# Five places in a two-block fp32 kernel: when rows are spread, loaded and multiplied around the stage borders

## What was changed

Roots' spread, at both norms with raw tiles (feed-forward, and keys and values): the sums over features move one step earlier on TensorE; the four small stores of the roots are divided between the queues of SyncE and ScalarE; VectorE turns the rows of roots ahead of its sums for the shift, not behind them; VectorE's two weight splits move behind the third row. First attention pair: the order of the halves becomes query, rotary, key; the low halves are made in turn with the last normalised keys; TensorE waits for the latter only before its first transposes. Decay rows: the first two loads of every group are issued before the waits for the stored inputs and the activated convolution. Kept projection: the first half of the kept group is loaded while the last tile is still at work, and the last tile's output stands between the second and the third of four steps of the first two output units, which run as a pair. Last down projection: its first two units run as a pair, ordered so that what needs the last low half comes last.

```diff
-HALVES = [("kr", 0)] + [(kind, pair) for pair in range(MH // 2) for kind in ("q", "k", "r")]
+HALVES = [("kr", 0)] + [(kind, pair) for pair in range(MH // 2) for kind in ("q", "r", "k")]
...
@@ -673,17 +677,16 @@
             def token_rows(n):
 
                 sp.wait_ge(g_turn, TURNS + n + 1)
-                for q in range(4):
-                    dst = bass.AP(scr_n.tensor, scr_n.offset + 32 * q, [[P, TT], [1, 32]])
-                    sp.dma_start(dst, g_turned[32 * q:32 * q + TT, 0, :]).then_inc(g_store, 16)
+                for q in range(2):
+                    sp.dma_start(token_place(q), g_turned[32 * q:32 * q + TT, 0, :]).then_inc(g_store, 16)
                 sp.wait_ge(g_store, 16 * (STORES + 4 * (n + 1)))
                 sp.dma_start(n_rs[:, :], scr_n[0:1, :].broadcast_to([P, T])).then_inc(g_land, 16)
 
             for t, up in ((0, 0), (0, 1), (1, 0), (1, 1)):
                 if (t, up) == (1, 0):
+                    token_rows(0)
                     sp.wait_ge(c_inv, INVERSES + 1)
                 gate_up(0, t, up)
-            token_rows(0)
...
+                tile_decays(i, 0)
+                tile_decays(i, 1)
                 for b in range(2):
                     sp.wait_ge(x_stored[b], 32 * (i + 1))
-                sp.wait_ge(cv_act, 6 * (i + 1))
+                sp.wait_ge(cv_act, 6 * i + 5)
                 for j in range(TT):
-                    if j == 0:
-                        tile_decays(i, 0)
-                    if j + 1 < TT:
+                    if j == 1:
+                        sp.wait_ge(cv_act, 6 * (i + 1))
+                    if 0 < j < TT - 1:
                         tile_decays(i, j + 1)
+                    if i == NG - 1 and j == TT - 1:
+                        sp.wait_ge(ss_y, TT * i + j - 1)
+                        kept_back(0, 2)
...
-            n = m_unit(NG - 1) + 6 + 3
-            sp.wait_ge(unit_done[n % 2], n // 2 + 1)
-            for f in range(4):
-                for part, tile in ((0, hH), (1, hL)):
-                    sp.dma_start(tile[:, f, :].bitcast(F32), scr_y[part][f, :, :]).then_inc(y_back[f // 2], 16)
+            kept_back(2, 4)
             out_panels(KEPT, (2, 3))
             out_panels(NG - 1, range(4))
...
                     if (i, c0) == (0, 0):
+                        token_rows(1)
                         sp.wait_ge(c_inv, INVERSES + 2 + NG + 1)
-            token_rows(1)
...
-                if n < 3:
-                    tile_spread(7 + n, 3 + n)
+                if n != 2:
+                    at_ = min(n, 2)
+                    tile_spread(7 + at_, 3 + at_)
             cr.next(HEAD_UNITS)
             pe.wait_ge(unit_free[(uc.n - 1) % 2], (uc.n + 1) // 2)
             pe.wait_ge(unit_free[uc.n % 2], uc.n // 2)
-            pe.wait_ge(h_app, 6)
-            pe.wait_ge(kr_landed, 64)
-            pe.wait_ge(qr_landed, 256)
...
-                (_, qh, ql), (_, kh, kl), (_, rh, rl) = (halves(3 * pair + 1 + n) for n in range(3))
+                (_, qh, ql), (_, rh, rl), (_, kh, kl) = (halves(3 * pair + 1 + n) for n in range(3))
...
                         pe.wait_ge(mla_ev[1], 2 * (k - 1) + half + 1)
+                    else:
+                        pe.wait_ge(h_app, 6)
...
-            paired(hr(), after={3: all_row_sums, 6: shift_sums}, over=True)
+            paired(hr(), after={2: all_row_sums, 6: shift_sums}, over=True)
...
+            def last_down():
+                both = fa.next(2)
+                wp, u0 = panel_ready(), unit_open()
+                p1, n1 = uc.at(1)
+                pair = ((u0, 0), (p1, P))
+
+                def part(up, c0, k, half, w, side, first=False, final=False):
+                    w0 = k * 512 + c0
+                    return mm(PU[:, up, half, :], w[:, wp, w0:w0 + P], side[:, k, half * 512:(half + 1) * 512],
+                              start=first, stop=final)
+
+                pe.wait_ge(f_act, both - 1)
+                for up, c0 in pair:
+                    if up == p1:
+                        pe.wait_ge(unit_free[p1], n1)
+                    for half in range(2):
+                        part(up, c0, 0, half, w_hi_t, f_hi, first=True)
+                        part(up, c0, 0, half, w_hi_t, f_lo)
+                        part(up, c0, 0, half, w_lo_t, f_hi)
+                pe.wait_ge(f_hi_s, both)
+                for up, c0 in pair:
+                    for half in range(2):
+                        part(up, c0, 1, half, w_hi_t, f_hi)
+                        part(up, c0, 1, half, w_lo_t, f_hi)
+                pe.wait_ge(f_act, both)
+                for up, c0 in pair:
+                    for half in range(2):
+                        last = part(up, c0, 1, half, w_hi_t, f_lo, final=True)
+                    last.then_inc(unit_done[up], 1)
+                uc.n += 2
+                for c in range(2):
+                    if c:
+                        wp = panel_ready()
+                    for u in range(4 * c or 2, 4 * c + 4):
+                        feat_unit(wp, u % 4 * P, P, 2, f_hi, f_lo, panel_last=u % 4 == 3)
...
-            down()
+            last_down()
...
+            def halves_kept(wp, mid):
+
+                up = unit_open()
+                for k in range(KD):
+                    for half in range(2):
+                        last = three(up, P, wp, k, half, k == 0, k == KD - 1)
+                    if k == KD // 2 - 1:
+                        mid()
+                pc.n += 1
+                unit_close(last)
+
+            def kept_out(mid, after):
+
+                wp, u0 = panel_ready(), unit_open()
+                p1, n1 = uc.at(1)
+                pair = ((u0, 0), (p1, P))
+                for k in range(4):
+                    if k % 2 == 0:
+                        pe.wait_ge(y_back[k // 2], 64)
+                    if k == 2:
+                        mid()
+                    for up, c0 in pair:
+                        if k == 0 and up == p1:
+                            pe.wait_ge(unit_free[p1], n1)
+                        w0 = k * 256 + c0
+                        for half in range(2):
+                            cols = slice(half * 512, (half + 1) * 512)
+                            mm(PU[:, up, half, :], w_hi_t[:, wp, w0:w0 + P], hH[:, k, cols], start=k == 0, stop=False)
+                            mm(PU[:, up, half, :], w_hi_t[:, wp, w0:w0 + P], hL[:, k, cols], start=False, stop=False)
+                            last = mm(PU[:, up, half, :], w_lo_t[:, wp, w0:w0 + P], hH[:, k, cols], start=False, stop=k == 3)
+                        if k == 3:
+                            last.then_inc(unit_done[up], 1)
+                pc.n += 1
+                uc.n += 2
+                for c in range(1, 4):
+                    wp = panel_ready()
+                    for u in range(2):
+                        feat_unit(wp, u * P, P, 4, hH, hL, panel_last=u == 1)
+                        if 2 * c + u in after:
+                            after[2 * c + u]()
...
-                    feat_unit(panel_ready(), 0, P, KD, hH, hL, mid=mid)
+                    if i == NG - 1 and f == 3:
+                        halves_kept(panel_ready(), mid)
+                    else:
+                        feat_unit(panel_ready(), 0, P, KD, hH, hL, mid=mid)
                     if late:
                         ssd_scores(i, 1)
                     ssd_out(i, 2 * f)
-            ssd_out(NG - 1, TT - 1)
-            group_out(KEPT, {3: lambda: group_sums(NG - 1), 4: lambda: group_spread(NG - 1)})
+            kept_out(lambda: ssd_out(NG - 1, TT - 1),
+                     {3: lambda: group_sums(NG - 1), 4: lambda: group_spread(NG - 1)})
...
+            def token_rows(n):
+
+                act.wait_ge(g_turn, TURNS + n + 1)
+                for q in range(2, 4):
+                    act.dma_start(token_place(q), g_turned[32 * q:32 * q + TT, 0, :]).then_inc(g_store, 16)
...
+                    square(KD - 1, *uc.at(-1))
                 raw_high(k, coef[:, 1, :], uc.at(k - KD))
-            square(KD - 1, *uc.at(-1))
             adds.next(KD - 1)
             root_columns(n_rt[:, 0:TT]).then_inc(c_root, 1)
             cr.next()
+            token_rows(0)
...
+                    if i == 0 and j == 5:
+                        decay_tables()
...
-            head_applied(8, 4)
-            head_applied(9, 5)
-            for n in range(4):
-                low(n)
+            for n in range(2):
+                low(2 * n)
+                low(2 * n + 1)
+                head_applied(8 + n, 4 + n)
...
+            token_rows(0)
             shift_rows(m("sh2", 0, 8), panels)
-            token_rows(0)
             ve.wait_ge(g_land, 16 * (LANDS + 1))
             row_scaled(0, coef[:, 1, :], n_rs[:, :])
             for k in range(KD):
                 if k < KD - 1:
                     row_scaled(k + 1, coef[:, 1, :], n_rs[:, :])
+                if k == 3:
+                    split()
                 row_low(k, m("sh2", 0, 8))
```

(54 more changed lines are left out.)

## The program it belongs to

```python
# first block
h = ada_norm(x, norm1_g[l], sh1, sc1)
# neighbourhood attention, latent attention and a short convolution, then
x = x + g1 * (mixed @ w_out[l])
h2 = ada_norm(x, norm2_g[l], sh2, sc2)
gt, up = jnp.split(h2 @ w_gu[l], 2, axis=-1)
x = x + g2 * ((jax.nn.silu(gt) * up) @ w_down[l])
# latent attention, per block of 128 queries
s = jnp.einsum('bqhd,bkhd->bhqk', qn, k_nope) + jnp.einsum('bqhr,bkr->bhqk', qr, k_r)
p = jax.nn.softmax(s.astype(jnp.float32) * scale, axis=-1)
# second block, mamba mixer: 4 groups, 8 chunks of 128 tokens
scores = jnp.einsum('btgn,bsgn->btsg', cc, bc)[..., None] * jnp.exp(seg)
yg = yg * lax.rsqrt(jnp.mean(yg * yg, axis=-1, keepdims=True) + EPS)
x = x + gate[:, None, :] * (y @ out_w)
# then keys and values, stick-breaking attention
hk = _modulate(x, kv_norm_g, kv_shift, kv_scale)
kv = hk @ kv_w
```

## Where the time went without the edit

| what | before |
|---|---|
| median of 3 runs (lowest to highest) | 3036.65 us (3031.62 to 3044.41) |
| profiled execution, its own time | 3039.33 us |
| profiled execution, span | 3037.3 us |
| granted TensorE clock, mean | 0.978 |
| busy, TensorE matmuls | 2895.0 us (95%) |
| busy, TensorE weight loads | 2289.4 us (75%) |
| busy, VectorE | 1839.5 us (61%) |
| busy, ScalarE | 1042.6 us (34%) |
| busy, GpSimd | 461.3 us (15%) |
| chain that ended last | PE 86%, DVE 7%, ACT 3%, issue 2%, DMA 2% |

### Profiler output for the unedited kernel

One profiled execution on the slowest core, in us unless ns is written; L12 is line 12 of the kernel. 1 busy time (PEld: TensorE's weight loads), 2 busy tenths in 40 slices (PEclk: granted clock), 3 DMA queues, 4 the chain that ended last, 5 costly groups with the idle time before them and its releaser, 6 DMA issues.

```text
span 3037.3 us, 40383 instructions
## 1 busy us (share of the span) xinstructions
PE 2895.0 (95%) x16384; PEld 2289.4 (75%) x16384; DVE 1839.5 (61%) x2043; ACT 1042.6 (34%) x1344; POOL 461.3 (15%) x502
## 2 busy tenths in 40 slices
PE   4998999999899999999898999999899999999989
PEld 4886567778788888888777888878677886666667
DVE  6557638753645555443586748577757246776783
ACT  4124446643311111111243424234423124444452
POOL 3002010001111111100102112021212002232340
PEclk7999989999999999999899999999999999999999
DMA  6454011101333333321124233153521331212121
GB/s 236 144 157 105 6 29 30 30 22 42 97 118 104 104 114 110 120 71 49 30 66 132 77 97 105 63 146 125 157 79 49 108 104 32 70 36 70 36 77 63
DMA packets 248826, 258.65 MB, mean 85 GB/s; under 512 B 15167, under 2 KB 209392, under 8 KB 248672
## 3 DMA queue, kind: packets, MB, share of 16 engines
q1 hardware_dynamic: 224384, 179.84, 19.3%
q0 software_dynamic: 18768, 59.06, 6.5%
q10 hardware_dynamic: 5520, 17.57, 1.5%
HBM read 223.41 MB, written 30.65 MB: 84 GB/s over the span
## 4 chain that ended last, share of the span: by engine, by line
PE 86%; DVE 7%; ACT 3%; issue 2%; DMA 2%; SPq 1%; DVEq 0%; ACTq 0%
PE PU L1060 17%; PE PU L1062 17%; PE PU L1061 17%; PE PM L1768 2%; PE PU L1746 2%; PE PM L1788 2%; PE PM L1756 2%; PE PU L1074 2%; PE PU L1436 2%; PE PU L1075 2%; PE PU L1076 2%; PE PM L1790 2%; PE PM L1789 2%; PE PU L1358 2%; PE PM L1448 1%
## 5 line engine op out<-in xcount | busy, mean ns | idle before, releaser
L1060 PE MATMUL PU<-hH,w_hi_t 128*128 128x512 f32 x1840 | 729.3, 396 | 4.4 <-DMA hL<-kept_group_low 2.7
L1062 PE MATMUL PU<-hH,w_lo_t 128*128 128x512 f32 x1840 | 720.6, 392 | 0.0
L1061 PE MATMUL PU<-hL,w_hi_t 128*128 128x512 f32 x1840 | 720.3, 391 | 0.0
L1060 PEld LDWEIGHTS PU<-hH,w_hi_t 128*128 128x128 f32 x1840 | 346.9, 189 | 78.9 <-DMA hL<-kept_group_low 3.1
L1062 PEld LDWEIGHTS PU<-hH,w_lo_t 128*128 128x128 f32 x1840 | 346.4, 188 | 75.2
L1061 PEld LDWEIGHTS PU<-hL,w_hi_t 128*128 128x128 f32 x1840 | 346.9, 189 | 71.5
L2586 DVE TENSOR_TENSOR w_lo_t<-w_raw,w_hi_t 128x1024 fp32r<-128x1024 f32 x181 | 235.6, 1302 | 268.2 <-ACT w_hi_t L1900 254.7
L1900 ACT ACTIVATE w_hi_t<-w_raw 128x1024 fp32r<-128x1024 f32 x167 | 174.6, 1046 | 445.2 <-PE PU L1062 338.2
L3137 DVE SCALAR_TENSOR_TENSOR xT<-PU,mod,xT 128x1024 f32<-128x1024 f32 x120 | 154.0, 1283 | 176.8 <-PE PU L1062 176.8
L1015 POOL TENSOR_SCALAR_AFFINE_SELECT s_keep<-s_keep 128x128 f32<-128x128 f32 x128 | 114.0, 907 | 484.1 <-ACT s_keep L2474 483.5
L3458 DVE TENSOR_TENSOR_SCAN s_keep<-s_keep,zero 128x128 f32<-128x128 f32 (+7 forms) x128 | 180.6, 1411 | 4.6 <-POOL s_keep L1015 4.6
(11 more groups left out here) (496 smaller groups left out, 5051.1 us busy)
## 6 DMA issues: line engine op xcount, KB each, us to landing
ada_w<-in_ada_w_dram POOLq DMA_DIRECT2D x64, 384.0 KB, 4.0
w_raw<-in_w_gu_dram SPq DMA_DIRECT2D x44, 512.0 KB, 3.7
w_raw<-in_m_in_w_dram SPq DMA_DIRECT2D x40, 512.0 KB, 3.9
ada_w<-in_w_ada_dram POOLq DMA_DIRECT2D x32, 512.0 KB, 4.5
seg<-decay_sums SPq DMA_DIRECT2D x32, 512.0 KB, 4.2
w_raw<-in_w_down_dram SPq DMA_DIRECT2D x22, 512.0 KB, 3.2
w_raw<-in_w_in_dram SPq DMA_DIRECT2D x17, 512.0 KB, 3.7
ada_w<-in_w_ada_dram SPq DMA_DIRECT2D x16, 512.0 KB, 16.0
```

The costliest lines, as they stand in the source:

```text
L1060: mm(PU[0:width, up, half, :], whi, aH[:, k, cols], start=k == 0, stop=False)
L1061: mm(PU[0:width, up, half, :], whi, aL[:, k, cols], start=False, stop=False)
L1062: last = mm(PU[0:width, up, half, :], wlo, aH[:, k, cols], start=False, stop=k == kt - 1)
```

## Expected

TensorE was taken to bound the kernel, its matmuls filling 95% of the span. From 3036.65 us, 22 us of gaps and 3 us of clock gave about 3012, put at 3013 us for other waits, 8 times in 10 between 2999 and 3030.

## Timing with the edit

Run time went down by 1.7%.

The changed kernel takes 2987.41 us (median of 4 runs, 2986.41 to 2990.71), the kernel before 3040.39 us in the runs beside it (3031.62 to 3044.41). The ratio is 0.9832, with a 95% interval of 0.9814 to 0.985: 53 us less by the medians. The profiled executions span 2985.5 and 3037.3 us, 51.8 us apart.

A forecast was written before the change was run, and what follows sets the result against it.

The forecast's parts named there:

- The decay rows: Around the first decay rows: a 3.92 us load on the chain can run early, giving back 4 of 8.85 us idle.
- The clock: Three windows granted 0.89, 0.84 and 0.91 lose about 5 us each; shorter gaps give back 3 us over all.
- The kept projection: Around the border to the kept projection: TensorE is idle 7.2 us, of which 5 us go.
- The two norms: At the two norms with raw tiles: TensorE waits 14.1 us for a weight split; 8 us go.
- The last down pair and the attention pair: Waits for low halves: 3 of 3.7 us go at the last down projection, 2 of 3.4 at the first attention pair.
- The rival: Early loads and reordered splits stall VectorE or ScalarE, weight panels are delayed: about 3045 us; slower by over 0.5%: chance 0.04.

## Afterwards

### Why the prediction fell short

The direction was right, and so was what bounds the kernel: forecast were 24 us less (3013 us, 2999 to 3030), measured are 53 us less (2987.41 us). The cause of the measured gain is that TensorE, 95% busy, lost idle time at seven borders, 33.7 of 33.9 us in all, and that its 16384 matmuls then took 17.9 us less because more of them ran at 2.4 GHz instead of 1.2 GHz. The largest single part is the early decay rows: put in alone they made the kernel 21.0 us faster, beside 11.4 us for the kept projection, 10.1 us for the roots' spread and 6.9 us for the attention pair with the last down pair. The prediction failed at two terms: the gaps at the decay rows, for which it gave 4 us and the profiles show 12.7 (8.59 and 4.15 us at two borders), and the clock, for which it gave 3 us and the profiles show 17.9. Its other gaps, 18 us together, came to 21 us.

Term by term (where a gain is told as a lead, it is how much earlier the same matmuls start in one profile than in the other):

- **The decay rows, forecast 4 us: of the gaps, this term failed most.** It priced one load of 3.92 us on the chain at the first group and said that other work stays in line there. With the early loads and ScalarE's earlier decay tables 0.26 of 8.85 us idle was left at that border. The early loads alone took the waits of 3.1 and 1.3 us for decay rows; ScalarE's earlier tables alone took the 4.4 us wait for the activated C rows. The prediction didn't price ScalarE's move at all: VectorE had stood 8.7 us for those tables, with the C rows' convolution behind them.
- **A second border was left out.** The loads are issued early in all four groups, and the last group had a gap too: 4.81 us idle at a clock of 0.91, from 2120 to 2160 us. With the early loads alone it was 0.66 us at 1.00, and the lead grew by 6.9 us. Groups 1 and 2 gained nothing (-0.1 us from 1645 to 2110 us), since TensorE didn't wait there.
- **The clock, forecast 3 us: measured 17.9 us between the profiled runs, the largest miss.** The prediction counted the loss in three windows at about 5 us each, 15 us, and then gave back a fifth of it. At the last down projection and at both decay-row borders the runs show that the low clock goes when the gap goes; at the kept projection it does in one of two profiles. At the last group's decay rows all five profiles with the gap have TensorE working 2.9 to 6.0 us at half clock, and the three without it have none. At the first group's decay rows, from 1600 to 1640 us, the granted clock was 0.91 with 8.85 us idle, 0.91 with 3.90 us (ScalarE's move alone), 0.96 with 4.45 us (the early loads alone), and 1.00 once the gap was gone. The Trainium skill's page "TensorE: Matmul & The Clock Gate", in Part 1 on the clock gate, says that the gate sets 1.2 or 2.4 GHz by how busy TensorE has been recently; the clocks with the gap and without it agree, though the two shortened gaps do not stand in order of their length. About 2 of the 17.9 us lie at no changed border, and part of the rest is luck of the profile: at the first group's decay rows three kernels that change nothing there were 2.5 to 3.1 us faster than the profiled kernel before, 1.0 to 2.2 us of it in idle time, and around the first attention pair one such kernel was 3.5 us faster. The whole is not luck: the four runs of the changed kernel lie between 2986.41 and 2990.71 us.
- **The kept projection, forecast 5 of 7.2 us idle: the gap was sized right.** In the changed kernel 5.3 us of it went (7.16 to 1.84). The lead grew by 9.5 us there, so 4.2 us are faster matmuls (clock 0.85 before and 1.00 after), of which kernels that leave this border alone also show up to 3.3 us. Put in alone, the kept projection's place gave 11.4 us.
- **The two norms, forecast 8 us: 10.1 us alone, near the forecast in part by luck.** The idle time fell by 7.2 us at the first norm and 3.8 us at the second, 11.0 us, but the matmuls of the second took 2.1 us longer. So the first norm gave 7.5 us and the second 1.7 us, though its wait of 6.4 us went. There TensorE now waits 2.4 us at the second raw panel's weight split, and all of the half clock that follows falls on matmuls, where before nearly half of it fell into the longer wait. VectorE comes to that split late, because it waits for ScalarE's high rows (3.4 us in three waits, before 0.9 us in one), which now stand behind ScalarE's squares; that is read from the trace and was not isolated in a run.
- **The last down pair and the attention pair, forecast 3 and 2 us: 6.9 us together.** The gaps of 3.7 and 3.4 us went, and waits of 1.3 and 1.2 us came, so that the idle time fell by 2.4 and 2.2 us: these gaps were sized right.
- **The rival, 3045 us by stalls in the fixed lists, did not come true.** Only the 2.4 us at the second norm is of its kind. No action of the places on each other shows: the four ratios multiply to 0.9832, the ratio of the whole, with about 9 us of room.

The second norm in the changed kernel, waits and then granted clock in windows of 5 us; it shows how little idle time came before a fall of the clock:

```profile
PE PU L1084 <- DVE w_lo_t L2685: 2.4, 1, 2.4
PE PM L1213 <- POOL n_acc L953: 0.2, 1, 0.2
```

```profile
2250.00:2255.00 5.00, 5.00 (x23) 4.13 (x22) 4.02 (x4) 2.66 (x3) 1.48 (x2) 1.00 0.00 0
2255.00:2260.00 5.00, 2.57 (x12) 1.81 (x11) 4.36 (x3) 2.13 (x3) 1.49 (x2) 1.00 0.00 0
2260.00:2265.00 5.00, 4.82 (x20) 3.93 (x18) 2.54 (x1) 0.36 (x1) 2.05 (x3) 0.52 0.02 3
2265.00:2270.00 5.00, 5.00 (x14) 4.03 (x14) 4.03 (x15) 0.18 (x1) 0.00 (x0) 0.50 0.19 71
2270.00:2275.00 5.00, 5.00 (x22) 4.08 (x22) 4.61 (x7) 2.23 (x2) 0.00 (x0) 0.96 0.64 183
```

TensorE is idle 2.43 us in the second window, and the next two, in which it is busy 9.82 of 10 us, are granted 0.52 and 0.50: about 5 us lost behind a gap of 2.4 us. The same place in the kernel before:

```profile
2325.00:2330.00 5.00, 0.99 (x5) 0.48 (x3) 4.94 (x5) 3.31 (x3) 0.00 (x0) 0.80 0.00 0
2330.00:2335.00 5.00, 2.60 (x6) 2.12 (x7) 4.03 (x5) 4.89 (x6) 0.00 (x0) 0.50 0.24 69
2335.00:2340.00 5.00, 5.00 (x17) 3.91 (x17) 4.96 (x5) 1.53 (x2) 0.00 (x0) 0.68 0.49 143
```

TensorE is idle 6.4 us of these 15, and its 2.60 us at 0.50 and 5.00 us at 0.68 lose about 3 us. So the idle time fell by 3.8 us and the loss by the clock rose by 2.

### What to carry to other kernels

When matmuls fill the span, price a gap on TensorE with the low clock behind it: here 34 us less idle time came with 18 us less matmul time. That is an average. By border the second figure ran from 5.0 us won to 2.1 us lost, and the clearest gains stand where the gap went away nearly whole. Count the borders at which a moved instruction acts, in every group of the loop, and price each engine's part of the move, above all where one engine waits in a fixed list for something that it needs only later. Places at different borders can then be tested and summed one by one; here the sum held to within about 9 us.

### What the runs showed of the hardware that was not expected

A wait of 2.4 us at the second norm was followed by about 10 us at half clock, all of it under matmuls (10.1 us; 9.9 us with the roots' spread alone). Around the wait of 6.4 us in the same place before, the half clock set in during the wait, and only 5.8 us of it fell on matmuls. So the shorter gap lost more by the clock, and of its 3.8 us less idle time 1.7 us were left. At the first norm, in contrast, a gap of 7.7 us went away and the matmuls took only 0.3 us less. And the clock's share changes from run to run: in the attention between 460 and 740 us, which the kernels with the loads alone and with the roots alone don't touch, they were 4.5 and 4.4 us slower than the profiled kernel before.
